# The first eight projection strips of a two-block transformer step: raw tokens multiplied first, the normalising root applied to finished columns

## The diff under test

The token loads of the first two tiles are cut into two halves of 512 channels, and weight strips 0 and 1 are loaded between them. TensorE starts with 12 matmuls on a constant tile. Tokens are transposed once, undivided; ScalarE and VectorE split them into `a_high` and `a_low` in halves of 256 tokens, with the gain in but not the root. Strips 0 and 1 are multiplied in halves of 256 columns (96 matmuls in all in place of 48), in an order that follows the arrival of the pieces; strips 2 to 7 are multiplied against `a_high` and `a_low` by 512 columns as before. The residual copy `x_t` is made by ScalarE from the same transposes. The roots of the four token tiles are spread over the partitions by four matmuls within strip 2, and VectorE multiplies every finished strip by them (`by_root`) before ScalarE's gelu. The divided tokens `h_high` and `h_low`, which strips 8 to 13 still use, are made piecemeal behind strips 3 to 7 (`NORM_AT`), the last of the eight tiles after strip 7; TensorE waits for all eight ahead of strip 8. ScalarE's squares for the gating norm move in between the gelus. Counters elsewhere are shifted to match. In the diff, long runs of removed lines are cut after their first line.

```diff
@@ -47,6 +47,9 @@
 N_END = N_ON + 8
 RAW = 2
 RING = 4
+HALF_S = S // 2
+RAW_PARTS = 2 * KT
+NORM_AT = [(0, 0), (0, 0), (0, 0), (0, 2), (2, 4), (4, 6), (6, 7), (7, 8)]
 
 
 V_MIX, V_FFN, V_N2, V_QL, V_KL, V_QN, V_KN, V_SGU = 0, 8, 16, 24, 26, 28, 29, 30
...
@@ -509,23 +512,32 @@
             act.activation(root[:, 0, 0:n], acc, ACT.Ln, bias=eps[:, 0:1], scale=1.0 / D).then_inc(s["norm_root"], 1)
             act.wait_ge(s["norm_root"], 2 * t + 3)
             act.activation(root[:, 0, 0:n], root[:, 0, 0:n], ACT.Exp, scale=-0.5).then_inc(s["norm_root"], 1)
-            for k in range(KT):
-                act.wait_ge(s["norm_scaled"], 8 * t - 4 + k + 1)
+            norm_highs(act, t, n, high)
+
+        def norm_highs(act, t, n, high, ks=(0, KT)):
+            for k in range(*ks):
+                act.wait_ge(s["norm_scaled"], 8 * t + k + 1)
                 act.activation(high(k), scaled[:, k % 2, 0:n], ACT.Copy).then_inc(s["norm_high"], 1)
 
-        def norm_dve(dve, t, src, gain, n, high, low):
-            dve.wait_ge(s["norm_root"], 2 * t + 4)
-            for k in range(KT + 1):
-                if k < KT:
-                    if k >= 2:
+        def norm_dve(dve, t, src, gain, by, n, high, low, ks=(0, KT)):
+            for k in range(ks[0], ks[1] + 1):
+                if k < ks[1]:
+                    if 8 * t + k >= 2:
                         dve.wait_ge(s["norm_low"], 8 * t + k - 1)
-                    dve.scalar_tensor_tensor(scaled[:, k % 2, 0:n], src(k), col(gain + k), root[:, 0, 0:n],
+                    dve.scalar_tensor_tensor(scaled[:, k % 2, 0:n], src(k), gain(k), by[:, 0:n],
                                              ALU.mult, ALU.mult).then_inc(s["norm_scaled"], 1)
-                if k >= 1:
+                if k > ks[0]:
                     dve.wait_ge(s["norm_high"], 8 * t + k)
                     dve.tensor_tensor(low(k - 1), scaled[:, (k - 1) % 2, 0:n], high(k - 1).bitcast(F32),
                                       ALU.subtract).then_inc(s["norm_low"], 1)
 
+        def of_half(h, k):
+
+            return ps[:, 4 + k // 2, k % 2 * HALF_S:(k % 2 + 1) * HALF_S]
+
+        def raw_at(parts, h, k):
+            return parts[:, k, h * HALF_S:(h + 1) * HALF_S]
+
         def xs(k):
             return x_t[:, k, :]
...
@@ -540,12 +552,16 @@
 
         @block.sync
         def _(sp):
-            sp.dma_start(x_tok[:, 0, :], x[0, 0:P, :]).then_inc(s["x_in"], 16)
             sp.dma_start(ident[:], c_ident).then_inc(s["ident_in"], 16)
-            sp.dma_start(x_tok[:, 2, :], x[0, 2 * P:3 * P, :]).then_inc(s["x_rest_in"], 16)
-            sp.wait_ge(s["x_in"], 32)
-            for n in range(RAW):
-                load_strip(sp, n)
+            sp.dma_start(x_tok[:, 0, 0:D // 2], x[0, 0:P, 0:D // 2]).then_inc(s["x_in"], 16)
+            load_strip(sp, 0)
+            for t in range(2):
+                sp.dma_start(x_tok[:, t, D // 2:D], x[0, t * P:(t + 1) * P, D // 2:D]).then_inc(s["x_rest_in"], 16)
+            load_strip(sp, 1)
+            sp.wait_ge(s["x_rest_in"], 32)
+            for t in (2, 3):
+                sp.dma_start(x_tok[:, t, :], x[0, t * P:(t + 1) * P, :]).then_inc(s["x_rest_in"], 16)
+            load_strip(sp, RAW)
             c = 1
 
             def const(dst, src):
@@ -563,9 +579,8 @@
                 for h in range(2):
                     const(rows_v[r:r + 1, h * 64:(h + 1) * 64], v)
             assert c == N_CONST, c
-            for n in range(RAW, 4):
-                load_strip(sp, n)
-            sp.wait_ge(s["in_turned"], KT + 3)
+            load_strip(sp, RAW + 1)
+            sp.wait_ge(s["norm_sq"], 4)
             sp.dma_start(ws_raw[:], w_s[0].rearrange("g i j -> i g j")).then_inc(s["meta_in"], 16)
             for n in range(4, N_GATE):
...
@@ -845,78 +860,102 @@
         @block.tensor
         def _(pe):
 
+            pe.wait_ge(s["ones_set"], 2)
+            for _ in range(12):
+                pe.matmul(ps[:, 0, 0:P], ones[:], ones[:], start=True, stop=True)
             pe.wait_ge(s["ident_in"], 16)
-            pe.wait_ge(s["ones_set"], 2)
             pe.wait_ge(s["consts_in"], 16)
             pe.transpose(ps[:, 4, 0:KT], rows_m[:], ident[0:KT, 0:KT]).then_inc(s["in_turned"], 1)
 
-            def raw_turn(t, bank):
-                for k in range(KT):
-                    mm = pe.transpose(ps[:, bank + k // 4, k % 4 * P:(k % 4 + 1) * P], x_tok[:, t, k * P:(k + 1) * P],
-                                      ident[:])
-                mm.then_inc(s["in_turned"], 1)
+            def turn_banks(h, bs):
+                for b in bs:
+                    if h:
+                        pe.wait_ge(s["x_ready"], b + 1)
+                    for k in (2 * b, 2 * b + 1):
+                        for t in range(2):
+                            mm = pe.transpose(ps[:, 4 + b, (k % 2 * 2 + t) * P:(k % 2 * 2 + t + 1) * P],
+                                              x_tok[:, 2 * h + t, k * P:(k + 1) * P], ident[:])
+                    mm.then_inc(s["in_turned"], 1)
+
+            def raw_pass(h, n, k, w, part, first=False, last=False):
+
+                return pe.matmul(ps[:, n, h * HALF_S:(h + 1) * HALF_S], w[:, n, k * P:(k + 1) * P], raw_at(part, h, k),
+                                 start=first, stop=last)
 
             pe.wait_ge(s["x_in"], 32)
             pe.wait_ge(s["cols_ready"], 1)
-            raw_turn(0, 4)
...
+            turn_banks(0, (0, 1))
+            pe.wait_ge(high_made, 1)
+            for k in range(4):
+                pe.wait_ge(s["raw_high"], k + 1)
+                raw_pass(0, 0, k, w_high, a_high, first=k == 0)
+            pe.wait_ge(s["x_rest_in"], 32)
+            turn_banks(0, (2, 3))
+            for k in range(4):
+                pe.wait_ge(s["raw_low"], k + 1)
+                raw_pass(0, 0, k, w_high, a_low)
+            for k in range(4, KT):
+                pe.wait_ge(s["raw_high"], k + 1)
+                raw_pass(0, 0, k, w_high, a_high)
+            pe.wait_ge(low_made, 1)
+            for k in range(KT):
+                raw_pass(0, 0, k, w_low, a_high)
+            pe.wait_ge(high_made, 2)
+            for k in range(KT):
+                raw_pass(0, 1, k, w_high, a_high, first=k == 0)
+            for k in range(4, KT):
+                pe.wait_ge(s["raw_low"], k + 1)
+                raw_pass(0, 0, k, w_high, a_low, last=k == KT - 1)
+            for k in range(KT):
+                raw_pass(0, 1, k, w_high, a_low)
+            pe.wait_ge(low_made, 2)
+            for k in range(KT):
+                raw_pass(0, 1, k, w_low, a_high, last=k == KT - 1)
+            pe.wait_ge(s["x_rest_in"], 64)
+            turn_banks(1, range(4))
+            for k in range(KT):
+                pe.wait_ge(s["raw_high"], KT + k + 1)
+                for n in range(2):
+                    raw_pass(1, n, k, w_high, a_high, first=k == 0)
+                    raw_pass(1, n, k, w_low, a_high)
+                pe.wait_ge(s["raw_low"], KT + k + 1)
+                for n in range(2):
+                    mm = raw_pass(1, n, k, w_high, a_low, last=k == KT - 1)
+                    if k == KT - 1:
+                        mm.then_inc(strip_used, 1)
+
+            def raw(k):
+                return a_high[:, k, :], a_low[:, k, :]
+
+            for n in range(2, N_QKV):
+                pe.wait_ge(low_made, n + 1)
+                if n >= 4:
+                    pe.wait_ge(s["sv_normed"], n - 3)
+                cut = 4 if n == 2 else KT
+                mm = product(pe, ps[:, n % 4, :], n, 0, P, KT, raw, ks=(0, cut))
+                if n == 2:
+                    pe.wait_ge(s["x_ready"], 8)
+                    pe.wait_ge(s["norm_root"], 4)
+                    for t in range(4):
+                        mm = pe.matmul(ps[:, 5, t * P:(t + 1) * P], x_root[:, t:t + 1].broadcast_to([P, P]), ident[:],
+                                       start=True, stop=True)
                     mm.then_inc(s["in_turned"], 1)
-
...
+                    pe.wait_ge(s["consts_in"], 16 * N_CONST)
+                    pe.wait_ge(s["more_in"], 16 * N_EARLY)
+                    pe.transpose(ps[:, 7, 0:88], rows_a[:], ident[0:88, 0:88])
+                    pe.transpose(ps[:, 7, 88:176], rows_b[:], ident[0:88, 0:88])
+                    pe.transpose(ps[:, 7, 176:176 + V_ROWS], rows_v[:], ident[0:V_ROWS, 0:V_ROWS])\
+                        .then_inc(s["in_turned"], 1)
+                    for k in range(KT):
+                        t = pe.transpose(ps[:, 6, k * META:(k + 1) * META], meta_tok[:, k * P:(k + 1) * P],
+                                         ident[0:META, 0:META])
+                    t.then_inc(s["in_turned"], 1)
+                    mm = product(pe, ps[:, n % 4, :], n, 0, P, KT, raw, ks=(cut, KT))
+                mm.then_inc(strip_used, 1)
                 if n == 2:
-                    pe.wait_ge(s["meta_ready"], 1)
-                if n >= 4:
-                    pe.wait_ge(s["gelu_done"], n - 3)
```

(184 more changed lines are left out.)

28 lines of the change are left out of this document (5 added, 23 removed).

## The computation

```python
def rmsnorm(x, gain):
    xf = x.astype(jnp.float32)
    y = xf * lax.rsqrt(jnp.mean(xf * xf, axis=-1, keepdims=True) + NORM_EPS)
    return (y * gain.astype(jnp.float32)).astype(x.dtype)
...
def chunked_spatial_gating(u, v, sgu_gain, w_s, b_s):
    B, S, _ = u.shape
    nc = S // SGU_CHUNK
    u = jax.nn.gelu(u)
    v = rmsnorm(jax.nn.gelu(v), sgu_gain)
...
    for l in range(DEPTH):
        h = rmsnorm(x, mix_norm[l])
        proj = h @ w_in[l]
        q, k, v, su, sv, g_a, g_b = jnp.split(proj, splits, axis=-1)
```

## Where the time went without the edit

| | |
|---|---|
| median of three runs | 1271.42 us (1271.23 to 1272.0) |
| profiled execution | 1273.79 us |
| its span in the profile | 1272.1 us |
| TensorE busy | 1250.4 us, 98% of the span |
| VectorE busy | 712.9 us, 56% |
| ScalarE busy | 464.1 us, 36% |
| GpSimd busy | 630.3 us, 50% |
| chain that ended last | 88% of it on TensorE |

### Profiler output for the unedited kernel

How to read it: one execution, slowest core, us unless ns; L and a number is a source line. 1 busy time by engine, 2 the same in 40 slices (tenths; PEclk the granted TensorE clock), 3 DMA queues, 4 the chain that set the end, 5 groups by cost and what they waited for, 6 DMA issues and landing times.

```text
span 1272.1 us, 19946 instructions
## 1 busy us (share of the span) xinstructions
PE 1250.4 (98%) x6772; PEld 1032.6 (81%) x6772; DVE 712.9 (56%) x1380; ACT 464.1 (36%) x1010; POOL 630.3 (50%) x418
## 2 busy tenths in 40 slices
PE   7999999999999999999999999999999999999998
PEld 6877777877788888888887878888888888888876
DVE  5236655566865545542223788778743566666640
ACT  3233333412322222221112466666511555555431
POOL 5443333238353444345654144444437877777722
PEclk9999999999999999999999999999999999999999
DMA  7422222223233323323334211111124332222113
GB/s 198 108 67 67 83 82 66 68 83 101 87 110 99 96 85 98 100 79 91 95 99 116 67 51 51 50 33 36 47 81 113 99 91 80 79 78 79 66 34 99
DMA packets 190611, 105.42 MB, mean 83 GB/s; under 512 B 19174, under 2 KB 186444, under 8 KB 190556
## 3 DMA queue, kind: packets, MB, share of 16 engines
q1 hardware_dynamic: 189748, 102.82, 28.5%
q10 hardware_dynamic: 376, 1.18, 0.2%
q0 software_dynamic: 432, 0.69, 0.2%
HBM read 102.57 MB, written 2.10 MB: 82 GB/s over the span
## 4 chain that ended last, share of the span: by engine, by line
PE 88%; DVE 5%; ACT 2%; POOL 2%; issue 2%; DMA 1%; ACTq 0%; DVEq 0%; SPq 0%; POOLq 0%
PE ps L393 20%; PE ps L394 19%; PE ps L395 19%; PE ps L424 8%; PE ps L1539 1%; PE ps L1541 1%; PE ps L1540 1%; PE ps L1456 1%; PE ps L1488 1%; PE ps L1210 1%; PE ps L1468 1%; POOL w_low L372 1%; PE ps L406 1%; PE ps L407 1%; DMA x_tok<-in_x_dram 1%
## 5 line engine op out<-in xcount | busy, mean ns | idle before, releaser
L372 POOL TENSOR_TENSOR w_low<-w_raw,w_high 128x1024 fp32r<-128x1024 f32 x180 | 440.7, 2451 | 438.7 <-DVE w_high L367 433.5
L393 PE MATMUL ps<-h_high,w_high 128*128 128x512 f32 x810 | 326.9, 404 | 0.5 <-DVE h_low L526 0.4
L394 PE MATMUL ps<-h_low,w_high 128*128 128x512 f32 x810 | 320.1, 395 | 0.0
L395 PE MATMUL ps<-h_high,w_low 128*128 128x512 f32 x810 | 318.8, 394 | 0.0
L367 DVE CAST w_high<-w_raw 128x1024 fp32r<-128x1024 f32 x183 | 141.7, 776 | 119.0 <-DMA w_raw<-in_w_in_dram 40.0
L393 PEld LDWEIGHTS ps<-h_high,w_high 128*128 128x128 f32 x810 | 152.2, 188 | 36.8 <-issue 3.0
L395 PEld LDWEIGHTS ps<-h_high,w_low 128*128 128x128 f32 x810 | 152.4, 188 | 34.8
L394 PEld LDWEIGHTS ps<-h_low,w_high 128*128 128x128 f32 x810 | 152.2, 188 | 32.8 <-issue 1.7
L1805 ACT ACTIVATE z<-ps,cv 128x512 f32<-128x512 f32 x42 | 32.7, 778 | 148.3 <-PE ps L395 148.3
L2427 DVE SCALAR_TENSOR_TENSOR z<-ps,cv,z 128x511 f32<-128x511 f32 x42 | 31.5, 749 | 92.6 <-ACT z L1805 92.6
L394 PE MATMUL ps<-m_low,w_high 128*128 128x512 f32 x176 | 69.4, 395 | 0.0
(11 more groups left out here) (393 smaller groups left out, 2410.5 us busy)
## 6 DMA issues: line engine op xcount, KB each, us to landing
w_raw<-in_w_in_dram SPq DMA_DIRECT2D x150, 256.0 KB, 3.2
w_raw<-in_w_up_dram SPq DMA_DIRECT2D x88, 256.0 KB, 3.2
w_raw<-in_w_out_dram SPq DMA_DIRECT2D x44, 256.0 KB, 3.0
w_raw<-in_w_down_dram SPq DMA_DIRECT2D x32, 256.0 KB, 3.0
w_raw<-in_w_down_dram SPq DMA_DIRECT2D x16, 192.0 KB, 2.6
rel<-in_rel_bias_dram SPq DMA_DIRECT2D x16, 192.0 KB, 3.6
w_raw<-in_w_ob_dram SPq DMA_DIRECT2D x8, 256.0 KB, 2.9
w_raw<-in_w_oa_dram SPq DMA_DIRECT2D x8, 256.0 KB, 4.3
```

The lines of the kernel that those rows point to most:

```text
L372: pool.tensor_tensor(w_low[:, n % RING, :], w_raw[:, n % RAW, :], w_high[:, n % RING, :].bitcast(F32), ALU.subtract).then_inc(low_made, 1)
L393: pe.matmul(acc, wh, mh, start=first and k == 0, stop=False)
L394: pe.matmul(acc, wh, ml, start=False, stop=False)
L395: done = pe.matmul(acc, wl, mh, start=False, stop=last and k == tiles - 1)
```

## Forecast, written ahead of the run

TensorE was taken to bound the kernel, with time to win only at the start: -7.5 + 0.5 + 3 - 0.5 = -4.5 us, 0.4 us allowed for slips, giving 1267.3 us, range 1263.8 to 1270.8.

## Measured

New time over old: 1.0046, so close to no change.

The changed kernel took 1278.11 us (1276.27 to 1279.3, median of 6 runs) against 1271.74 us for the kernel before (6 runs): a ratio of 1.0046, 95% interval [1.0035, 1.0058]. It is slower by about 6 us, where a gain of 4 us was forecast. The profiled executions have spans of 1277.5 us and 1272.1 us, 5.4 us apart; the one of the kernel before took 1273.79 us, 2 us more than its median, and the one of the change 1279.24 us, 1.1 us more than its own, so the two traces show about 1 us less than the medians do.

A forecast was written before the change was run, and what follows sets the result against it.

The forecast's parts named there:

- the start would be won: At the start, strips 0 and 1 end near 23 us in place of about 31 us: 7.5 us won.
- Only 0.5 us was to be given back: Against the gain at the start, the root's matmuls on TensorE cost about 0.5 us.
- four steps: Ahead of strip 8: root multiplication, scaling, high copy, low part of the last tile, 0.6 to 0.75 us each; 3 us idle.
- nothing else would follow the wait: Behind strip 8's wait: TensorE has the rest to itself; the sum holds only 3 us idle for this wait.
- what is won or lost at strip 8 reaches the end: From strip 8 on: what is won there should reach the end, as TensorE has the rest to itself.
- wait in strip 9 for the sums of the gating squares: The wait of 0.5 us for the squares' sums goes, as the squares are taken earlier.
- the forecast of -4.1 us: Whole kernel: terms sum to -4.5 us, with 0.4 us allowed for slips between engines; 1267.3 us predicted.

## Review

### Why the prediction was wrong

**The main cause.** The change was forecast to gain 4 us and lost 6. What it lost is the wait of TensorE for the last divided tile ahead of strip 8: 6.3 us of idle, and 2.0 us more because the clock stood at 1.2 GHz behind it (granted 0.51). The wait was twice as long as forecast because VectorE's scaling of the divided tiles stood still while GpSimd subtracted: with one operand of it read from PSUM in place of SBUF the wait fell to 2.8 us and the kernel took 1272.03 us. With that wait all but taken away (the last tile divided one strip sooner, and the weights rounded behind the division) the kernel took 1269.96 us, 8.2 us less than the change's 1278.11 us.

**That the start would be won: right, but a term was left out.** Two strips were to be done at 23 us, 7.5 us sooner; strip 2 began at 24.6 us in place of 31.2 us, 6.6 us sooner. Only 0.5 us was to be given back. In fact 1.9 us of small matmuls stand in strip 2 (27.4 to 29.3 us): the spreading of the roots, and the transposes of gains and meta tokens, which before lay ahead of strip 2 and were part of the 31.2 us. At strip 7's end 4.4 us were left, where 7 us had been reckoned.

**That four steps would make a wait of 3 us: right in kind, wrong in size, and this is the main step that failed.** At strip 8 TensorE was to wait for the root, the scaling, the high copy and the low part of the last tile. The steps were sized from operations that ran beside nothing else, or read only one tensor of SBUF: 0.6 to 0.75 us each. The scaling of a divided tile reads two tensors of SBUF, the tokens and the roots, and the rounding of a weight strip ahead of it starts a subtraction of 2.4 us on GpSimd. The first scaling of each round then took 2.45 us in place of 0.75 us, and VectorE's round 5.7 us, as long as a strip on TensorE (5.6 us). VectorE, which the meta tokens' norm had made late by the time strip 3 was done, could not catch up, and the last steps began late and met GpSimd once more. That lateness is in part the same collision: two scalings of the meta tokens took 4.14 us beside GpSimd in place of 0.46 us, though no run took these away alone. With the roots read from PSUM, one operand of one operation, the scalings took 0.70 us, the round 4.25 us, the wait 2.8 us, and the kernel 1272.03 us. So of the 6.3 us of idle time 2.8 us are the four steps as forecast, and 3.5 us are the collision. The prediction took each step at the price that it has alone; it did not ask what GpSimd would be doing in the same microsecond.

The Trainium skill has this in "SBUF — State Buffer", section "Who interferes with whom": a VectorE instruction with two SBUF inputs contends with a GpSimd instruction that reads SBUF, since its second input comes through the interface that the two share. These traces agree: 2.45 against 0.70 us with the second input in SBUF or in PSUM.

**That the order of the rounding matters.** A first remedy, to round the next strip behind the division, changed nothing (1278.21 us): a VectorE that is late goes from the rounding straight into its next round, and meets the same subtraction there. The collision hangs on what runs at the same time, not on the order within a round.

**That nothing else would follow the wait: wrong.** The clock was not in the sum at all. With the wait filled by idle matmuls, and its end within 0.7 us of where it was, strip 8 ran at 0.23 us a matmul almost from the first in place of 0.43, and the kernel took 1274.18 us, 3.9 us less than the change. Of these the trace gives 1.9 us to the clock.

**That what is won or lost at strip 8 reaches the end: mostly right.** The traces of the change and of the kernel before are 3.3 to 3.5 us apart from strip 9 to about 980 us. In the second block's neighbourhood attention the changed kernel lost 1.9 us more on balance, at waits for GpSimd (0.6 us) and VectorE. Of the latter, 1.1 us each at one and the same instruction, the trace before holds one and that of the change two; four of the five variants have none and one has one. From strip 9 to the end the profiles of the change and its five variants moved by -1.8 to +1.9 us against the kernel before, in no order that follows the edits. What decides these steps was not tested and stays open; it is up to 2 us of the 6.

The sum as measured: -4.4 us at strip 7's end, 6.5 us to strip 8's start (6.3 us of it idle), 2.0 us for the clock, -0.6 us for the kernel before's wait in strip 9 for the sums of the gating squares, which went as forecast, and 1.9 us in the attention: 5.4 us, the difference of the spans. Against the forecast of -4.1 us the miss is 3.5 us of collision, 2.6 us at the start, 2.0 us of clock and 1.9 us in the attention, less 0.5 us of small terms. In the medians the collision is about the whole loss of 6 us (the traces show 3.9 us of that), but not the whole miss: with the roots read from PSUM the kernel drew level with the one before (1272.03 against 1271.58 us) and did not gain the 4 us.

### What to carry to other kernels

Before work is moved to an engine that has free time, look at what its neighbour does at that moment: an operation of VectorE that reads two tensors of SBUF should be priced beside GpSimd's work, not by the row in which it ran alone, and one operand kept in PSUM can take most of the collision away (the wait fell from 6.3 to 2.8 us here). An engine whose round is as long as the round of the one that it feeds cannot make up a late start (5.7 against 5.6 us here); price the round, not the share of busy time. A serial chain of several engines ahead of a matmul can cost twice, as idle time and as a lower clock behind it (6.3 and 2.0 us here); divide the last piece one round sooner, or keep TensorE at work.

### What the runs showed of the hardware that had not been expected

A short operation is held as long as a long one. The scaling of the meta tokens, 16 columns wide, took 4.14 us for two beside two subtractions of GpSimd in a row, and 0.23 us each once these had ended:

```profile
33.15 4.14 DVE L527 SCALAR_TENSOR_TENSOR scaled<-meta_t,cv,root 128x16 f32<-128x16 f32 x2
...
37.41 0.23 DVE L527 SCALAR_TENSOR_TENSOR scaled<-meta_t,cv,root 128x16 f32<-128x16 f32 x1
...
32.12 5.14 POOL L375 TENSOR_TENSOR w_low<-w_raw,w_high 128x1024 fp32r<-128x1024 f32 x2 [3.67 <-DVE w_high L370]
```

In the changed kernel the clock fell within the wait of 6.3 us (0.80 granted from 61.2 to 67.7 us). It fell behind shorter waits too, but only after TensorE had started again. Through 2.8 us of idle (roots from PSUM) and 2.5 us (last tile one strip sooner) it was granted at 1.00; strip 8's first matmuls still stood 0.23 to 0.34 us apart, and from the fourth on 0.43 us, with 0.50 and 0.51 granted. Behind 0.8 us (last tile sooner and rounding later) and behind the wait filled with idle matmuls it stayed at 1.00. TensorE had worked without a gap for over 30 us ahead of each of these waits.
